# Query blocks spread among K and V blocks, cache copies and stores regrouped, down blocks placed between up pairs

**Trace summary.** One profiled execution on the slowest core, in us unless ns is written; L12 is line 12 of the kernel. 1 busy time (PEld: TensorE's weight loads), 2 busy tenths in 40 slices (PEclk: granted clock), 3 DMA queues, 4 the chain that ended last, 5 costly groups with the idle time before them and its releaser, 6 DMA issues.

```text
span 504.6 us, 6133 instructions; the slowest of 8 cores (496.5 to 504.6 us)
## 1 busy us (share of the span) xinstructions
PE 420.4 (83%) x2372; PEld 282.3 (56%) x2372; DVE 275.1 (55%) x466; ACT 231.5 (46%) x285; POOL 1.8 (0%) x9
## 2 busy tenths in 40 slices
PE   2785899999998069999599999997949587788793
PEld 2433878876754068976376676864515354454452
DVE  0364662311253113203365666689376789999993
ACT  2317462211345032211345546566356387877761
POOL 0001000000000000000000000000000000000000
PEclk9965699999998669999989999999779899999997
DMA  7999959799999993292999964099999588999400
GB/s 203 344 336 334 319 151 290 238 260 260 257 271 266 257 311 147 55 254 96 255 235 269 312 232 173 12 304 319 356 321 347 222 290 283 293 292 285 177 1 21
DMA packets 17970, 121.73 MB, mean 241 GB/s; under 512 B 3035, under 2 KB 3419, under 8 KB 4723
## 3 DMA queue, kind: packets, MB, share of 16 engines
q1 hardware_dynamic: 17058, 119.42, 77.4%
q10 hardware_dynamic: 884, 1.92, 1.2%
HBM read 120.13 MB, written 12.28 MB: 262 GB/s over the span
## 4 chain that ended last, share of the span: by engine, by line
PE 54%; DVE 19%; DMA 15%; issue 6%; ACT 3%; SPq 1%; DVEq 0%; ACTq 0%
PE bank L1129 12%; DVE w_lo L777 11%; PE bank L1057 10%; PE bank L1058 9%; PE bank L1059 9%; DMA raw<-in_w_k 7%; PE bank L1201 4%; DMA raw<-in_w_ada 4%; PE bank L1226 3%; DMA out_v_new<-vN 2%; PE bank L1099 2%; DMA brows<-in_g_rows 2%; ACT w_hi L568 2%; PE bank L1210 2%; DVE cv L1010 2%
## 5 line engine op out<-in xcount | busy, mean ns | idle before, releaser
L777 DVE TENSOR_TENSOR w_lo<-raw,w_hi 128x2048 fp32r<-128x2048 f32 x73 | 166.6, 2288 | 124.1 <-ACT w_hi L568 124.0
L568 ACT ACTIVATE w_hi<-raw 128x2048 fp32r<-128x2048 f32 x73 | 139.5, 1912 | 65.9 <-DMA raw<-in_w_k 23.3
L1057 PE MATMUL bank<-w_hi,h_hi 128*67 128x512 f32 (+2 forms) x184 | 75.6, 411 | 17.9 <-DVE w_lo L777 15.0
L1059 PE MATMUL bank<-w_hi,h_lo 128*67 128x512 f32 (+2 forms) x184 | 73.5, 400 | 0.0
L1058 PE MATMUL bank<-w_lo,h_hi 128*67 128x512 f32 (+2 forms) x184 | 73.4, 399 | 0.0
L1129 PE MATMUL bank<-h_hi,w_hi 128*128 128x258 f32 (+1 forms) x160 | 38.0, 304 | 21.8 <-issue 16.1
L1057 PEld LDWEIGHTS bank<-w_hi,h_hi 128*67 128x67 f32 (+2 forms) x184 | 28.5, 155 | 36.3 <-issue 25.1
L1129 PEld LDWEIGHTS bank<-h_hi,w_hi 128*128 128x128 f32 x160 | 28.1, 205 | 25.2 <-issue 19.1
L1129 PE MATMUL bank<-h_lo,w_hi 128*128 128x258 f32 (+1 forms) x160 | 37.1, 298 | 0.0
L1129 PE MATMUL bank<-h_hi,w_lo 128*128 128x258 f32 (+1 forms) x160 | 37.0, 297 | 0.0
L1059 PEld LDWEIGHTS bank<-w_hi,h_lo 128*67 128x67 f32 (+2 forms) x184 | 28.5, 155 | 15.0 <-issue 1.7
(11 more groups left out here) (181 smaller groups left out, 524.7 us busy)
## 6 DMA issues: line engine op xcount, KB each, us to landing
raw<-in_w_ada SPq DMA_DIRECT2D x24, 1024.0 KB, 15.8
raw<-in_w_up SPq DMA_DIRECT2D x22, 1024.0 KB, 7.3
raw<-in_w_down SPq DMA_DIRECT2D x11, 1024.0 KB, 5.6
raw<-in_w_z SPq DMA_DIRECT2D x8, 1024.0 KB, 20.4
out_cache<-in_cache SPq DMA_DIRECT2D x18, 414.0 KB, 15.2
raw<-in_w_k SPq DMA_DIRECT2D x6, 1024.0 KB, 17.3
raw<-in_w_v SPq DMA_DIRECT2D x6, 1024.0 KB, 18.1
raw<-in_w_q SPq DMA_DIRECT2D x6, 1024.0 KB, 14.6
```

The lines of the kernel that those rows point to most:

```text
L568: act.activation(w_hi[n % SLOTS][:, :], raw[BUF[s]][:, :], ACT.Copy).then_inc(hi_act, 1)
L777: dve.tensor_tensor(w_lo[n % SLOTS][:, :], raw[BUF[s]][:, :], w_hi[n % SLOTS][:, :].bitcast(F32), ALU.subtract).then_inc(lo_dve, 1)
L1057: pe.matmul(out, hi[:, kt, cols], a, start=first and j == 0, stop=False)
L1059: ins_ = pe.matmul(out, lo[:, kt, cols], a, start=False, stop=last and j == len(kts) - 1)
```

**Starting point.**

| what | before |
|---|---|
| median of 3 runs | 508.53 us (508.06 to 508.88) |
| profiled execution | 506.53 us |
| its span, slowest of 8 cores (496.5 to 504.6) | 504.6 us |
| PE busy | 420.4 us (83%) |
| DVE busy | 275.1 us (55%) |
| ACT busy | 231.5 us (46%) |
| DMA | 121.73 MB, mean 241 GB/s |
| chain that ended last | PE 54%, DVE 19%, DMA 15%, issue 6% |

**Reference program.**

```python
mod = silu(c) @ w_ada + b_ada                       # shifts, scales and gates, 6 x 1024
h = modulate(rms_norm(x, g_pre_mix), shift_m, scale_m)
u, q, k, v, z_pool, z_att = split(h @ w_in)         # q, k, v: 3 groups x 512
y_pool = pool_mix(u_ext, pos, w_pool_map, pool_scale) @ w_proj_pool
for gi, (win, dil) in enumerate(((128, 1), (512, 4), (2048, 16))):
    o_g, lse_g = windowed attention of q_g over k_ext, v_ext, keys dil apart
    new_kv += k_ext[:, -keep:], v_ext[:, -keep:]    # outputs: the caches moved on by one row
y_att = merge_groups(outs, lses) @ w_proj_att
mix = (sigmoid(z_pool) * y_pool + sigmoid(z_att) * y_att) @ w_out
x = x + gate_m * rms_norm(mix, g_post_mix)
h = modulate(rms_norm(x, g_pre_ffn), shift_f, scale_f)
hc = b_conv + sum(hu_ext[:, j:j + T] * w_conv[j] for j in range(3))   # hu = h @ w_up, 2 x 2816
a, b = split(hc)
x = x + gate_f * rms_norm((gelu(a) * b) @ w_down, g_post_ffn)
```

**Change tried.** Query blocks are no longer in a row: the two of group 0 stand ahead of the first K block of group 2, the others between its K and V blocks. Copies of the caches are issued two beside each of seven K and V blocks, then one beside each u block, instead of beside four of five loads from `("K", 1, 1)` on. Raw buffers 4 and 5 stay usable for longer. The rows of the new token's V have a semaphore of their own (`row_out`), and DVE waits for it alone ahead of the second head's scores. The last gate rows have a place (`brows_f`) and semaphore of their own. In the feed-forward stage the down block of pair n - 4 follows the up pair n, and GELU and gate are three pairs back.

```diff
@@ -64,6 +64,7 @@
 UPC = FF // 256
 NADA, EARLY, LATE = 12, 4, 10
 GATES = (4, 5, 10, 11)
+DOWN_LAG = 4
 
 
 V_BADA, V_GM, V_GF, V_PS = 0, 48, 56, 64
@@ -78,8 +79,10 @@
 
     late, folds = [("adl", n, h) for n in range(EARLY, LATE) for h in range(2)], []
     proj = [[(x, g, h) if x != "kN" else (x, g) for x, h in (("K", 0), ("K", 1), ("V", 0), ("kN", 0), ("V", 1))] for g in range(NG)]
-    queries = [("own", "q", 0, 0), ("own", "q", 0, 1), ("own", "q", 1, 0), ("qT", 0), ("own", "q", 1, 1), ("own", "q", 2, 0), ("qT", 1), ("own", "q", 2, 1)]
-    for st in proj[0] + proj[1] + queries + proj[2]:
+    q = [[("own", "q", n, h) for h in range(2)] for n in range(NG)]
+    k0, k1, v0, kn, v1 = proj[2]
+    far = [*q[0], k0, q[1][0], ("qT", 0), q[1][1], k1, q[2][0], ("qT", 1), q[2][1], v0, ("qT", 2), kn, v1]
+    for st in proj[0] + proj[1] + far:
         s += [st, *folds]
         folds = []
         if st == ("K", 0, 0):
@@ -88,8 +91,6 @@
             s.append(("h", 4))
         if st == ("V", 0, 0):
             s.append(("h", 5))
-        if st == ("K", 2, 0):
-            s.append(("qT", 2))
         n = 0 if st[0] not in "KV" else 2 if st[1] else st[2]
         for x in late[:n]:
             s.append(x)
@@ -117,15 +118,20 @@
     s += [("norm",)] + [("ada", n) for n in range(LATE, NADA)] + [("hT2",)]
     after_first = {0: ("fold", LATE), 1: ("fold", LATE + 1)}
 
-    main = [("own", "up", i, h) for i in range(UPC) for h in range(2)] + [("down", i) for i in range(UPC)]
-    for i, st in enumerate(main):
-        s.append(st)
-        if i in after_first:
-            s.append(after_first[i])
-        for lag, kind in ((6, "gate"), (5, "gelu"), (3, "conv"), (2, "huT")):
-            n, odd = divmod(i - lag, 2)
-            if not odd and 0 <= n < UPC:
-                s.append((kind, n))
+    def follow(*later):
+        return [(kind, n) for kind, n in later if 0 <= n < UPC]
+
+    for n in range(UPC + DOWN_LAG):
+        if n < UPC:
+            s.append(("own", "up", n, 0))
+        if n == 0:
+            s.append(after_first[0])
+        s += follow(("gelu", n - 3), ("huT", n - 1))
+        if n < UPC:
+            s.append(("own", "up", n, 1))
+        if n == 0:
+            s.append(after_first[1])
+        s += follow(("gate", n - 3), ("conv", n - 1), ("down", n - DOWN_LAG))
     return s + [("end",)]
 
 
@@ -183,8 +189,10 @@
 last_in = {}
 for s, (_, st) in enumerate(SUBS):
     allowed = [0, 1, 2, 3]
-    if s < SUB_OF[("K", 2, 1)]:
-        allowed += [4, 5]
+    if s < SUB_OF[("V", 2, 0)]:
+        allowed.append(5)
+    if s <= SUB_OF[("own", "u", 1, 1)]:
+        allowed.append(4)
     if s > SUB_OF[("own", "u", 1, 1)]:
         allowed += [6, 7, 8, 9]
     b = min(allowed, key=lambda x: last_in.get(x, -1) if x < 6 or x in last_in else s - len(allowed))
@@ -193,7 +201,9 @@
     USES.append(sum(x == b for x in BUF))
     last_in[b] = s
 MASK_AFTER = max(s for s in range(len(SUBS)) if BUF[s] == 5)
-FIRST_COPY = SUB_OF[("K", 1, 1)]
+COPY_BESIDE = {("own", "u", n, h): 1 for n in range(2) for h in range(2)}
+COPY_BESIDE.update({("own", "z", n, h): 1 for n in range(4) for h in range(2)})
+COPY_BESIDE.update({st: 2 for st in (("K", 1, 1), ("V", 1, 0), ("V", 1, 1), ("K", 2, 0), ("K", 2, 1), ("V", 2, 0), ("V", 2, 1))})
 
 
 BANK = {}
@@ -371,7 +381,7 @@
         nat, qN, v_new = [early(f"nat{i}", [DA]) for i in range(2)], [early(f"qN{i}", [DA]) for i in range(2)], early("v_new", [DA])
 
         late = over(r_mask, r_mask + SCOLS * 4)
-        pooledT = late("pooledT", [KT, M])
+        pooledT, brows_f = late("pooledT", [KT, M]), late("brows_f", [2, 512])
         late = over(r_S, r_S + 2 * SCOLS * 4)
         mixT_hi, mixT_lo = late("mixT_hi", [KT, M], F32R), late("mixT_lo", [KT, M], F32R)
 
@@ -392,6 +402,7 @@
         hi_act, lo_dve, split_used, whole_used = (sem(x) for x in ("hi_act", "lo_dve", "split_used", "whole_used"))
         dve_step, pool_step = sem("dve_step"), sem("pool_step")
         c_in, vec_in, fold_in, x_in, ident_in, misc_in, brow_in, hist_in, xr_in = (sem(x) for x in ("c_in", "vec_in", "fold_in", "x_in", "ident_in", "misc_in", "brow_in", "hist_in", "xr_in"))
+        browf_in = sem("browf_in")
         x_in, pool_in, sq_used = [x_in, sem("x_in1")], sem("pool_in"), sem("sq_used")
         act_mod, own_copied = sem("act_mod"), sem("own_copied")
         dec_modulated, dec_hi = sem("dec_modulated"), sem("dec_hi")
@@ -404,7 +415,7 @@
         summed, updated, xn_ready, h2_ready, h2_hid, h2_lod = (sem(x) for x in ("summed", "updated", "xn_ready", "h2_ready", "h2_hid", "h2_lod"))
         tap2, gelud, gated, g_lod, hsc_ready = (sem(x) for x in ("tap2", "gelud", "gated", "g_lod", "hsc_ready"))
         y_ready, y_out = sem("y_ready"), sem("y_out")
-        k_out, v_out, u_out, hu_out, copy_out = (sem(x) for x in ("k_out", "v_out", "u_out", "hu_out", "copy_out"))
+        k_out, v_out, row_out, u_out, hu_out, copy_out = (sem(x) for x in ("k_out", "v_out", "row_out", "u_out", "hu_out", "copy_out"))
 
         block = ctx.enter_context(nc.Block())
 
@@ -523,7 +534,7 @@
                     full(sp, ("PV", NS - 1))
                     sp.dma_start(x_rows[0:PADROWS, :], ins["x_rows"]).then_inc(xr_in, 16)
 
-                n = s >= FIRST_COPY and s % 5 > 0
+                n = COPY_BESIDE.get(st, 0)
                 for dst, src in copies[:n]:
                     sp.dma_start(dst, src).then_inc(copy_out, 16)
                 copies = copies[n:]
@@ -539,7 +550,8 @@
             sp.wait_ge(y_out, 64)
             sp.wait_ge(copy_out, 16 * (n_copies + 2))
             sp.wait_ge(k_out, 16 * 2 * NG)
-            sp.wait_ge(v_out, 16 * 2 * NG)
+            sp.wait_ge(v_out, 16 * (NG + 1))
+            sp.wait_ge(row_out, 16 * 2)
             sp.wait_ge(new_moved, 16 * 2)
             sp.wait_ge(u_out, 16 * 2)
             sp.wait_ge(hu_out, 16)
@@ -600,10 +612,9 @@
 
                             act.wait_ge(u_out, 32)
                         act.activation(ada_rows[:, n % 2, :], b[:, :], ACT.Copy).then_inc(free(("ada", n)), 1)
-                if kind == "fold" and st[1] in (GATES[0], GATES[2]):
-                    j = GATES.index(st[1]) + 1
-                    act.wait_ge(gates_done, j)
-                    act.dma_start(brows[0:PADROWS, :, :], gate_rows(j)).then_inc(brow_in, 16)
+                if st == ("fold", GATES[0]):
+                    act.wait_ge(gates_done, 1)
+                    act.dma_start(brows[0:PADROWS, :, :], gate_rows(1)).then_inc(brow_in, 16)
                 if kind == "h":
                     p = st[1]
                     if p < 2:
@@ -646,10 +657,10 @@
                         b = full(act, ("V", g, 4))
                         if g == 2:
                             act.wait_ge(new_moved, 16)
-                            act.wait_ge(v_out, 16 * 4)
+                            act.wait_ge(row_out, 16)
                         act.activation(v_new[0:1, :], b[0:1, :], ACT.Copy).then_inc(free(("V", g, 4)), 1)
                         freed(act, ("V", g, 4))
-                        act.dma_start(outs[f"cache1{g}"][WINS[g] - 1:], v_new[0:1, :]).then_inc(v_out, 16)
+                        act.dma_start(outs[f"cache1{g}"][WINS[g] - 1:], v_new[0:1, :]).then_inc(row_out, 16)
                         act.dma_start(vN[0][M + g - 1:M + g, 1, :], v_new[0:1, :]).then_inc(new_moved, 16)
                         freed(act, ("V", g, 3))
                         act.dma_start(outs["v_new"][g], vN[g][P - OWN:, 3, :]).then_inc(v_out, 16)
@@ -709,6 +720,7 @@
                     if j:
 
                         act.dma_start(brows[0:PADROWS, :, :], gate_rows(2)).then_inc(brow_in, 16)
+                        act.dma_start(brows_f[0:PADROWS, :, :], gate_rows(3)).then_inc(browf_in, 16)
                 if kind == "own" and st[1] == "out" and st[3] == 1:
                     n = st[2]
                     b = full(act, st[:3])
@@ -826,11 +838,15 @@
                     b = full(dve, st)
                     if n in GATES:
                         j, half = n // 6, n % 2
-                        dve.wait_ge(brow_in, 16 * (GATES.index(n) + 1))
+                        rows = brows_f if n == GATES[3] else brows
+                        if n == GATES[3]:
+                            dve.wait_ge(browf_in, 16)
+                        else:
+                            dve.wait_ge(brow_in, 16 * (GATES.index(n) + 1))
                         c = slice(512 * half, 512 * half + 512)
-                        dve.tensor_tensor(gg[j][0:M, c], b[0:M, :], brows[0:M, 0, :], ALU.add).then_inc(free(st), 1)
+                        dve.tensor_tensor(gg[j][0:M, c], b[0:M, :], rows[0:M, 0, :], ALU.add).then_inc(free(st), 1)
                         freed(dve, st)
-                        dve.tensor_tensor(gg[j][0:M, c], gg[j][0:M, c], brows[0:M, 1, :], ALU.mult).then_inc(gates_done, 1)
+                        dve.tensor_tensor(gg[j][0:M, c], gg[j][0:M, c], rows[0:M, 1, :], ALU.mult).then_inc(gates_done, 1)
```

(2 more changed lines are left out.)

**Outcome.** The edit saved 4.2% of the run time.

The changed kernel is faster: the ratio of its time to that of the kernel before is 0.9575 (95% interval 0.9531 to 0.9618), which is 487.1 us against 508.7 us. The forecast was 485 us with a range of 476 to 496. The profiled execution took 487.97 us, its span is 486.1 us on the slowest core (475.7 to 486.1).

What follows compares the result with a forecast made beforehand. Holes of PE and DMA around the query blocks, the V store and DVE in feed-forward were taken to lie on the path that sets the end: 14 + 3 + 6.8 = 23.8 us off 508.53, so 485 us, range 476 to 496.

Steps and rivals of the forecast that it cites:

- The main cause: 145 to 195 us: PE idles 18.7 us around six query blocks in a row; spreading queries and copies saves 14 us.
- The next K block waits for its weights: 145 to 181 us: with queries and cache copies fetched in a row, PE's next K block waits for weights; within the 14 us.
- Copies onto the heavy blocks: K and V blocks: moving cache copies onto heavy blocks, with queries spread, fills one hole with the other; within the 14 us.
- The clock: 145 to 195 us: a granted clock of 0.77 and 0.86 costs some more beside PE's idle time; no separate size.
- The V store: 238 to 252 us: DVE need no longer await the 12.30 us store of new V rows; 3 us saved.
- The gate rows: Feed-forward stage: DVE stands 4.80 us for gate rows, which own rows remove; 4.8 us saved.
- The reorder of up and down blocks: End of feed-forward: only down blocks are left and PE carries the end, 20.49 of 23 us; down blocks between up pairs save 2 us.
- The pace of that stage: Feed-forward: a triple costs DVE 9.56 us and asks DMA for 3 MB, about 314 GB/s, below the 326 seen.
- The way to end slower: Three split slots couple PE, ACT, DVE, 11 triples stall 2.5 us each; copies delay stores and weights: about 512 us; slower 0.04.

**Why the prediction was right, and where it was wrong.**

**The main cause, PE idle beside a full DMA while six query blocks ran in a row: right, and the size too.** The prediction took 14 us for filling that hole. From the first K output (kT) to the last v_new copy the kernel took 180.7 us before and 167.2 changed, 13.5 us less, of 21.6 us in all. PE's idle stretch ahead of the first K block of group 2 was 16.1 to 18.7 us long on the eight cores before, and 4.4 to 6.7 us changed. The order of the query blocks is the main cause: two kernels that differ in it alone, both with the copies issued as before, took 496.4 us (queries in a row) and 486.4 us (spread), 179.6 and 168.7 us in the stretch, and 16.9 to 17.8 and 5.8 to 8.9 us in the hole. That the size fits so closely is partly luck: how much of the hole would stay was a choice (18.7 us of idle time, less a few), and the low clock that was to be saved with it stayed. A query block gives PE some 3 us of work for 1 MB, a K block 11.7; DMA moved 276 to 289 GB/s in both kernels, and in the middle of this stretch (145 to 181 us) PE worked 17.70 us with the queries in a row and 26.34 us with them spread. The loads are issued in order through the buffers: before, the load of the first K block of group 2 was issued at 143.98 us (core 4), behind all queries, and changed at 128.37 us (core 1), behind two:

```profile
143.98 0.58 SPq L505 DMA_DIRECT2D raw<-in_w_k  x1
...
157.31 0.33 SPq L505 DMA_DIRECT2D raw<-in_w_k  x1
```

```profile
128.37 0.33 SPq L516 DMA_DIRECT2D raw<-in_w_k  x1
...
147.63 0.66 SPq L516 DMA_DIRECT2D raw<-in_w_k  x1
```

**"The next K block waits for its weights": wrong in the mechanism.** In the kernel before its weights were split at 166.4 us, and PE began at 181.12. It waited for a PSUM bank, freed by a small copy on ACT (the last query's, 180.45 to 181.02) that stood in program order behind a split done ahead, which waited 14.31 us for the block after next. With that copy moved ahead of the split in the kernel before, PE began the block at 165.58 us, but the kernel gained only 2.4 to 2.8 us (502.5 against 505.3; ratio 0.9952), since the next late load stopped ACT again and PE stood 10.48 us one block later. The late loads are thus the larger cost; the copy turns the lateness of a block still to come into a wait of the present one. The changed kernel keeps a hole of 5.89 us of the same kind: ACT's split at 155.96 us waits 7.20 us for query weights, and PE begins the K block right behind the copy that follows it (core 1):

```profile
155.96 1.91 ACT L580 ACTIVATE w_hi<-raw 128x2048 fp32r<-128x2048 f32 x1 [7.20 <-DMA raw<-in_w_q]
157.77 0.57 ACT L678 ACTIVATE qN<-bank 67x512 f32<-67x512 f32 x1
```

```profile
158.44 0.76 PE L1145 MATMUL bank<-h_hi,w_hi 128*128 128x258 f32 x2 [5.89 <-issue]
159.01 0.63 PE L1145 MATMUL bank<-h_lo,w_hi 128*128 128x258 f32 x2
```

**"Copies onto the heavy blocks": named as a part of the gain, and nearly idle in it.** With the copies issued as before and the queries spread the kernel took 486.4 us, no more than the changed one by the time and 3.3 us more by the ratio to the kernel before, and the stretch was 1.5 us longer. Beside queries in a row they are worth more, 6.8 us (179.6 against 172.8 us); that both fill the same hole is the likely reason, and not shown by itself. The two raw buffers that stay longer, which the prediction left out, are worth 1 us at most (168.2 against 167.2).

**The clock: the prediction counted the low clock around the hole as a cost that filling it would save; behind the hole that cost stayed.** The granted clock is 0.50 from 158 to 162 us in the changed kernel, the lower of its two levels (1.2 GHz), right after the hole of 5.89 us, and the K block's matmuls start 0.43 us apart in pairs, not 0.24. That block took 14.15 us and the one after it 11.71; before, it took 13.44 us behind a hole of 16.14 us. On the eight cores it is 13.2 to 14.4 us before and 13.2 to 14.5 changed. The Trainium skill, page "TensorE: Matmul & The Clock Gate", section "What's actually happening", says that the throttled state is the default and activity releases it. By that rule the trace agrees: the clock is 1.00 while PE works up to 152 us, falls within the hole, and is 1.00 again from 165 us on, with PE busy.

**The V store, 3 us: near on the cores that waited for it, seen in the traces alone.** The prediction read that DVE need not await the store of new V rows. Before, DVE stood 3.07 to 3.70 us for this store of 128 KB, which took 12.30 us, on cores 0, 2, 4 and 6, and on the other four not at all. In the changed kernel the wait is gone. On cores 0, 2, 4 and 6 the stretch from the v_new copy to the last head took 88.8 to 89.8 us before and 86.3 to 86.7 changed. But on cores 1, 3 and 5 it rose from 85.0 to between 86.5 and 86.9 us, for a reason that stays open, so the median fell by 0.9 us only. No kernel put this wait back alone. The Trainium skill, page "DMA: Bandwidth & Descriptors", section "Issuing engines are not separate DMA queues", says that transfers begun by different engines run on the same 16 DMA engines and interleave. This case agrees: the store comes from ACT, and its 12.30 us fell in a window in which SP issued weight loads and cache copies and DMA's share was 0.85.

**The gate rows, 4.8 us: right.** Before, DVE stood 4.80 us for the last gate rows. With them back in the shared place the feed-forward stage took 124.1 us against 119.2, 4.9 us more, and the median span of the cores at the usual clock was 484.9 us against 480.9.

**The reorder of up and down blocks, 2 us: wrong, nothing of it shows.** With the up blocks ahead of the down blocks again the stage took 118.4 us against 119.2, a difference smaller than that between kernels with one and the same order (117.5 to 119.2). The prediction read that PE carries the last stretch (20.49 us busy of 23) and expected time back there. But DVE bounds the stage in both orders, and the order takes no split away from it: near the end it had stood only 0.97 us. In the new order the last gates come behind DVE's last split, so PE waits 1.86 and 2.04 us for them; then its granted clock is 0.57 from 471 to 475 us, and the last down block takes 1.6 us longer (eight matmuls 0.43 us apart and not 0.23). Seven of the eight cores show this and took 119.2 or 119.3 us; on core 7 the clock fell one block earlier, and the stage took 116.9 us. That wait and that clock are what the step missed.

**The pace of that stage: right, but not its margin.** Two up blocks and a down block take (441.72 - 422.33) / 2 = 9.70 us, close to the 9.56 forecast from DVE's work. The prediction put their loads at 314 GB/s, below the 326 seen before. Three blocks are 3.15 MB, so 9.56 us ask for 329 GB/s, and the changed kernel ran at 321 to 330 GB/s with DMA's share at 0.97 to 1.00 from 412 to 442 us: DMA was full there beside DVE, which was busy 9.48 to 9.75 of every 10 us (windows of core 1: length, busy PE, PEld, DVE, ACT, POOL, clock, DMA share, GB/s):

```profile
412.00:422.00 10.00, 9.30 (x44) 5.56 (x43) 9.48 (x17) 8.12 (x10) 0.00 (x0) 1.00 1.00 321
422.00:432.00 10.00, 8.92 (x42) 5.34 (x41) 9.75 (x20) 7.61 (x10) 0.00 (x0) 1.00 0.97 324
432.00:442.00 10.00, 9.28 (x44) 5.52 (x42) 9.49 (x18) 7.75 (x10) 0.00 (x0) 1.00 0.99 330
```

The forecast of 485 us lies 2 us below the measured 487.1, as much as the reorder was to bring.

**The way to end slower did not come:** the prediction feared that each group of three blocks would stall 2.5 us; with three split slots DVE stood 0.26 to 0.31 us in every second group.

**What to carry to other kernels.**

When weights stream in order through a few buffers, arrange the blocks by the ratio of their work to their bytes: here six light blocks in a row, ahead of heavy ones, cost 10.0 us against a spread order. When the chain calls a long wait "issue", look at what every other engine does just before it ends: here a copy of 0.57 us that frees a bank, queued behind a split done ahead. And look first which engine bounds a stage: where DVE is busy 43.67 of 45 us, giving PE a better pattern moved its waits and not the end, and a wait just ahead of PE's last block cost it the clock as well.

**What the runs showed that was not expected.**

A cure for one in-order wait can be worth nearly nothing: the hole of 16.14 us shrank to 0.73 us and 10.48 us of it came back one block later. Two remedies for one hole do not add: queries spread gain 10.9 us with the copies as before and 5.6 us with the copies moved. And the cores fall into two groups, of which only one waits for the late store: before, the last head's oN began at 326.5 to 327.9 us on cores 0, 2, 4 and 6 and at 320.1 to 321.2 us on the others; part of that is the store's wait, and part, 1.6 to 3.3 us, was there at the v_new copy already and stays unexplained.
